# Rotary partner rows by transfers within SBUF, and a projection begun on six of eight chunks

## The chip, the cores and the metric

The kernel runs on the eight NeuronCores of one Trainium2 chip. Each core works on its own sample, and no core talks to another. Shared are the weights' values, not the memory traffic: each core loads its own copy. The metric is the device time in microseconds of the slowest core.

A core has TensorE (PE: matmuls, with its weight loads PEld), VectorE (DVE), ScalarE (ACT), GpSimd (POOL) and SyncE (SP). In this kernel POOL and SP issue all transfers, POOL those that convert float32 to bfloat16 on the way.

## The reference

One transformer layer with 1024 channels, run with the same weights for two kinds of tokens. A core has 1024 sample tokens (two blocks of 512, numbers 0 and 1) and 2 x 256 prompt tokens (block 2).

```
shift1, scale1, gate1, ... = split(silu(cond) @ w_ada + b_ada, 6)
h = rmsnorm(x, n1) * (1 + scale1) + shift1
xf, q, k, v = split(h @ w_in)              # 256 | 768 | 768 | 768
q, k = rmsnorm per head of 64              # six heads, two halves of 64 each
q, k = apply_axial_rope(q), (k)            # sample tokens only
o = softmax(q1 k1) v - lam * softmax(q2 k2) v       # per head, with 512 cached keys
x = x + gate1 * ([fourier(xf), rmsnorm(o)] @ w_out)
x = x + gate2 * conv_glu(rmsnorm(x) ...)   # 2816 channels
```

The rotary step pairs each channel with a partner 16 channels away: of every 32 channels, the first 16 and the last 16 change places,

```
rope_half(x): x1, x2 = split(x, 2); return [x1*cos - x2*sin, x2*cos + x1*sin]
```

so that a product with cos of the row itself and a product with (signed) sin of the partner row are added.

## The kernel before

Everything is held transposed, channels on the 128 partitions and tokens along the row. The program is written by hand for each engine: every engine has its own list, and semaphores with counted waits hold them together. No scheduler moves anything.

**The front.** x of a block comes in quarters of two chunks (128 channels a chunk, eight chunks). ScalarE squares them (`square_x`), TensorE sums them over channels (`sumsq1`, L507), ScalarE makes 1/rms by Ln and Exp (`rstd_of`, L903 and L905), VectorE multiplies (`norm1`, L1114), and VectorE and ScalarE apply scale and shift per chunk to give h in bfloat16 (`h_on_dve` L1124, `h_on_act` L916). The blocks come in the order 2, 0, 1. Scale and shift come from `w_ada` in eight pieces of 256 columns: four for the scale, then four for the shift (`ada_part`, L499, matmuls of 2 columns), each part evicted at once (`ada_mods`, L1100), and G1 made from the scale (L1105).

**The projection.** 42 units, each 128 output channels by 512 tokens, in the order of the table `order`; a unit is eight matmuls of 512 columns (`project`, L540). Step t issues project(t), then the work of earlier units. For a unit of q or k (`m >= 2`) the steps are:

- ScalarE squares it (L944), one matmul gives the mean square per head (`mean_square`, L549, at step u+1), ScalarE makes 1/rms (L951, L953), VectorE normalises (`normalised`, L1160, at step u+1).
- For sample tokens (24 units of the 42): POOL casts the row (L1442) and makes the product with cos (L1447); TensorE swaps partners with a permutation matrix (`rotate`, L556, at step u+3) into one PSUM bank; VectorE multiplies that with sin (L1171) and adds (L1174) (`roped`, at step u+3).

Four PSUM banks hold the units' outputs in turn; project(u) waits until the unit four before it has left its bank. At twelve steps (`T_V`) TensorE also does one value tile: eight matmuls of 256 and eight of 512 columns (L620, L622). The normalisation of block 1 (`norm1(2, ...)`) is put into VectorE's list at steps 8 to 11 (`xn1_at`), and unit 16 is the first to use it.

**The queues.** POOL issues its loads early, in the order x of block 0, the scale pieces, the shift pieces, half of w_in, the rotary table, the other half, x of block 1, further w_in. SP issues constants, and during the projection the stores of new keys (L1549) and values (L1555); at the end it stores y (L1568).

**The seam.** Attention begins with score units; unit 2 of them waits for all 36 normalised q/k units and for all 24 products with sin, since its PSUM bank held the rotated rows (`pair_free`):

```
elif n == 2:
    h.wait_ge(qn_ok, 36)
    h.wait_ge(t2_ok, 24)
```

Of the kernel before, what the change touches and what calls it, by code (L numbers as in the profile page):

```python
# [24 lines left out]
def build_nc():  # L25
# [31 lines left out]
    with es:  # L57
# [74 lines left out]
        t1_r = [carve(R0 + 98592 + i * 2048, [128, 512]) for i in range(2)]  # L132
        t2_b = carve(R0 + 129408, [128, 512])
# [79 lines left out]
        fu_mm, fu_eva, fu_evd = sem("fu_mm"), sem("fu_eva"), sem("fu_evd")  # L213
        fs_mm, fs_b, fs_t, fs_ok = sem("fs_mm"), sem("fs_b"), sem("fs_t"), sem("fs_ok")
        f2_mm, f2_eva, f2_evd = sem("f2_mm"), sem("f2_eva"), sem("f2_evd")
# [38 lines left out]

        def last_unit(g):

            return max(u for u in range(NU) if order[u][0] // 4 == g)
# [5 lines left out]
        pj_banks = (2, 4, 0, 1)  # L263
# [4 lines left out]
        def h_count(parts, i, k):  # L268

            return sum(len(p) for p in parts[:i]) + sum(1 for c_ in parts[i] if c_ <= k)  # L270
# [221 lines left out]
        def pe_program(h):  # L492
            def ada_part(j, slots, landed, bk):
                for qq in range(4):
                    h.wait_ge(landed[qq], 16)
                    for c2 in range(2):
                        c = 2 * qq + c2
                        for k in range(8):
                            ins = h.matmul(bank(bk, 2, 2 * c), slots[qq][:, k, c2 * 128:(c2 + 1) * 128], sT[:, k, :], start=(k == 0), stop=(k == 7))  # L499
                    ins.then_inc(ada_mm, 1)  # L500

            def sumsq1(i, q):
                if i == 2:
                    h.wait_ge(ada_ev, 2)
# [10 lines left out]
            ada_part(1, wa0[0:4], d_wa0[0:4], 6)  # L515
            ada_part(0, wa0[4:8], d_wa0[4:8], 7)


            def project(u):
# [7 lines left out]
                if u == 0:  # L527
                    h.wait_ge(ln1_ok, 2)
                if u >= 4 and order[u - 4][0] < 2:
                    h.wait_ge(xf_cp, xf_no[u - 4] + 1)  # L530
                if u >= 4 and order[u - 4][0] >= 2:
                    h.wait_ge(qn_ok, qk_no[u - 4] + 1)
                for k in range(8):
                    if u in first_unit:
                        i = first_unit.index(u)
                        if k in h_dve[i]:
                            h.wait_ge(h_d, h_count(h_dve, i, k))
                        else:
                            h.wait_ge(h_a, h_count(h_act, i, k))
                    ins = h.matmul(bank(pj_banks[u % 4]), win_slots[g][:, k, mc * 128:(mc + 1) * 128], hT[:, k, b * 512:(b + 1) * 512],  # L540
                                   start=(k == 0), stop=(k == 7))
                ins.then_inc(pj_mm, 1)
# [82 lines left out]
            for t in range(T_END):  # L625
# [11 lines left out]
                if is_rope(t - 3):  # L637
                    rotate(t - 3)
# [4 lines left out]
            def pair_free(n):  # L643
# [10 lines left out]
                else:  # L654
                    for what, k, bk in slots[n - 3][1]:
# [10 lines left out]
                        else:  # L666
                            h.wait_ge(ada_ev, 2 + k + 1)
# [219 lines left out]
        def act_program(h):  # L887
# [19 lines left out]
            def h_on_act(i, q0, q1):  # L907
                b = n1_blocks[i]
                cnd = 0 if b < 2 else 1
                if i == 0:  # L910
                    h.wait_ge(s_G, 1)
                    h.wait_ge(ada_ev, 2)
# [6 lines left out]
            for i in range(2):  # L919
                for q in range(4):  # L920
                    square_x(i, q)
                rstd_of(i)
            h.wait_ge(s_pre, 5)
            h.activation(out=lam_t[:, 2:4], in_=lam_t[:, 0:2], func=AF.Exp).then_inc(s_cexp, 1)
            h_on_act(0, 0, 4)
            h_on_act(1, 0, 4)


            def squared(u):
                m, b = order[u]  # L930
                h.wait_ge(pj_mm, u + 1)
                src_ = bank(pj_banks[u % 4])
                if m < 2 and b == 1:
                    h.wait_ge(xr_ok, 1)
                    h.activation(out=xh[:, m:m + 1], in_=bank(pj_banks[u % 4], 1), func=AF.Copy).then_inc(xh_ok, 1)
# [138 lines left out]
        def dve_program(h):  # L1074
# [59 lines left out]
            for i in range(2):  # L1134
                for q in range(4):
                    h_on_dve(i, q)
# [556 lines left out]
```

## Time and profile before

| | us |
|---|---|
| median of three runs (742.61 to 748.05) | 743.28 |
| the profiled execution's own time | 743.58 |
| its span, slowest core (core 6) | 742.5 |
| TensorE busy | 675.8 |
| VectorE / ScalarE / GpSimd busy | 387.4 / 351.1 / 138.7 |
| share of TensorE in the chain that ended last | 78% |

The span has these parts: loading and normalising to 54 us, the projection to 183, attention with the Fourier part and the output projection to about 410, the FFN to the end. Times of rows count from the start of the span. An engine's busy time says how much it did; what an engine waited for is in brackets behind a row of the timeline, and is inferred from semaphores: where the engine named had long been done, it was something else. Matmuls overlap: one of 512 columns is listed with 0.38 us, while the next starts 0.216 us after it.

### The profile page before, as it was taken

The numbers are of one execution on the slowest core, as the hardware profiler recorded it, in microseconds if no ns is written. First come the engines' busy times: TensorE is split into PE (matmuls) and PEld (weight loads), VectorE is DVE, ScalarE is ACT, GpSimd is POOL, SyncE is SP. The second block draws the span as 40 slices with busy tenths as digits, with TensorE's granted clock in tenths as the row PEclk, the third lists the DMA queues.
The fourth block names the chain that finished last, engine by engine and source line by source line (L and its number), as shares of the span: only waits on it lengthen the run. The fifth ranks groups of instructions, "written<-read, shape, count | busy, mean of one in ns | idle before, by whom it ended". The sixth has DMA issues, their size and how long they took to land.

```text
span 742.5 us, 13815 instructions; the slowest of 8 cores (735.3 to 742.5 us)
## 1 busy us (share of the span) xinstructions
PE 675.8 (91%) x4752; PEld 349.1 (47%) x4810; DVE 387.4 (52%) x714; ACT 351.1 (47%) x452; POOL 138.7 (19%) x186
## 2 busy tenths in 40 slices
PE   1429799999998899999999999999999999999998
PEld 0114344544665666767544444444444444444443
DVE  0253745667588865656687655555565545111111
ACT  1426745666878998999555432333323232000000
POOL 6002135656211322321131001101110000000000
PEclk9999999999999999999999999999999999999999
DMA  8999921700799143531259313233322222311111
GB/s 214 170 195 224 192 60 36 135 16 15 129 218 239 14 76 58 80 65 31 114 79 172 77 30 48 40 55 57 58 43 43 40 40 40 95 57 57 57 57 57
DMA packets 29603, 64.69 MB, mean 87 GB/s; under 512 B 5344, under 2 KB 12896, under 8 KB 28384
## 3 DMA queue, kind: packets, MB, share of 16 engines
q0 software_dynamic: 20640, 50.34, 37.8%
q1 hardware_dynamic: 8896, 13.46, 5.3%
q8 instruction: 42, 0.69, 0.4%
q14 instruction: 25, 0.20, 0.1%
HBM read 93.15 MB, written 9.44 MB: 138 GB/s over the span
## 4 chain that ended last, share of the span: by engine, by line
PE 78%; DVE 8%; DMA 6%; issue 4%; ACT 3%; POOL 1%; DVEq 0%; ACTq 0%; POOLq 0%
PE ps_all L883 15%; PE ps_all L845 14%; PE ps_all L834 14%; PE ps_all L540 9%; PE ps_all L727 9%; DMA arena<-w_ada 6%; PE ps_all L706 5%; PE ps_all L622 3%; PE ps_all L793 2%; PE ps_all L690 2%; PE ps_all L620 1%; ACT arena L1017 1%; DVE arena L1313 1%; PE ps_all L549 1%; DVE arena L1124 1%
## 5 line engine op out<-in xcount | busy, mean ns | idle before, releaser
L1017 ACT ACTIVATE arena<-ps_all 128x1024 bf16<-128x1024 f32 x156 | 149.9, 1028 | 19.0 <-PE ps_all L707 18.3
L883 PE MATMUL ps_all<-arena 128*128 128x512 bf16 x518 | 113.6, 379 | 0.5
L845 PE MATMUL ps_all<-arena 128*128 128x512 bf16 x496 | 111.8, 379 | 1.2 <-DVE arena L1391 0.8
L834 PE MATMUL ps_all<-arena 128*128 128x512 bf16 x492 | 111.6, 379 | 1.4 <-DVE arena L1326 0.7
L727 PE MATMUL ps_all<-arena 128*128 128x129 bf16 x1248 | 90.9, 220 | 0.7 <-issue 0.2
L540 PE MATMUL ps_all<-arena 128*128 128x512 bf16 x330 | 82.5, 394 | 4.8 <-DVE arena L1124 4.3
L727 PEld LDWEIGHTS ps_all<-arena 128*128 128x128 bf16 x1248 | 71.6, 97 | 24.2 <-issue 22.6
L883 PEld LDWEIGHTS ps_all<-arena 128*128 128x128 bf16 x528 | 51.6, 98 | 62.4 <-issue 0.3
L845 PEld LDWEIGHTS ps_all<-arena 128*128 128x128 bf16 x504 | 49.3, 98 | 60.4 <-issue 1.2
L834 PEld LDWEIGHTS ps_all<-arena 128*128 128x128 bf16 x504 | 49.3, 98 | 60.4 <-issue 1.2
L1071 ACT ACTIVATE arena<-arena 128x1536 f32<-128x1536 f32 (+1 forms) x22 | 31.3, 1424 | 84.4 <-DVE arena L1394 75.6
L1405 DVE SCALAR_TENSOR_TENSOR arena<-ps_all,mods,arena 128x512 f32<-128x512 f32 x24 | 18.0, 751 | 93.2 <-PE ps_all L883 93.2
L706 PE MATMUL ps_all<-arena 64*128 64x256 bf16 x312 | 53.9, 272 | 8.5 <-ACT arena L1017 4.9
L1398 DVE TENSOR_TENSOR arena<-arena,ps_all 128x512 bf16<-128x512 f32 x63 | 39.6, 683 | 37.5 <-ACT arena L1071 37.5
L1387 DVE SCALAR_TENSOR_TENSOR arena<-ps_all,vec,arena 128x1023 f32<-128x1023 f32 x22 | 28.2, 1282 | 58.6 <-ACT arena L1068 55.9
L540 PEld LDWEIGHTS ps_all<-arena 128*128 128x128 bf16 x336 | 33.7, 101 | 46.6 <-issue 10.9
L707 PE MATMUL ps_all<-arena 64*128 64x256 bf16 x312 | 54.3, 275 | 0.2 <-issue 0.2
L1063 ACT ACTIVATE arena<-ps_all,vec 128x1024 f32<-128x1024 f32 x22 | 26.5, 1202 | 48.5 <-PE ps_all L834 48.5
L1160 DVE SCALAR_TENSOR_TENSOR arena<-ps_all,vec,arena 128x512 f32<-128x512 f32 (+1 forms) x36 | 26.9, 748 | 30.2 <-ACT arena L953 30.0
L1516 POOL DMA_DIRECT2D arena<-w_gate x19 | 10.3, 545 | 165.9 <-PE ps_all L845 153.3
L1447 POOL TENSOR_TENSOR arena<-arena 128x512 f32<-128x512 f32 x24 | 34.9, 1455 | 0.0
L944 ACT ACTIVATE arena<-ps_all 128x512 bf16<-128x512 f32 x36 | 21.5, 597 | 28.3 <-PE ps_all L540 27.7
(154 smaller groups left out, 802.4 us busy)
## 6 DMA issues: line engine op xcount, KB each, us to landing
arena<-w_ada POOLq DMA_DIRECT2D x24, 512.0 KB, 11.5
arena<-xT POOLq DMA_DIRECT2D x3, 2048.0 KB, 11.8
yT<-arena SPq DMA_DIRECT2D x24, 256.0 KB, 2.0
arena<-w_gate POOLq DMA_DIRECT2D x22, 256.0 KB, 4.0
arena<-w_up POOLq DMA_DIRECT2D x22, 256.0 KB, 4.8
arena<-w_down POOLq DMA_DIRECT2D x8, 704.0 KB, 8.1
arena<-xT POOLq DMA_DIRECT2D x8, 512.0 KB, 36.5
arena<-w_in POOLq DMA_DIRECT2D x3, 1024.0 KB, 35.1
```

The costliest lines, as they stand in the source:

```text
L540: ins = h.matmul(bank(pj_banks[u % 4]), win_slots[g][:, k, mc * 128:(mc + 1) * 128], hT[:, k, b * 512:(b + 1) * 512], start=(k == 0), stop ...
L706: h.matmul(bank(pr[0], 256, 256 * jj), kt[0:64, :], q[0:64, :], start=True, stop=True)
L707: ins = h.matmul(bank(pr[1], 256, 256 * jj), kt[64:128, :], q[64:128, :], start=True, stop=True)
L727: ins = h.matmul(o_region(c, qb), E[:, c, jj * 256 + qb * 128:jj * 256 + (qb + 1) * 128], v_tile(g, 2 * j + jj, half), start=first and jj ...
L834: ins = h.matmul(bank(ffn_bank(f, b)), wg(f)[:, k, :], hT[:, k, b * 512:(b + 1) * 512], start=(k == 0), stop=(k == 7))
L845: ins = h.matmul(bank(ffn_bank(f, 3 + b)), wu(f)[:, k, :], hT[:, k, b * 512:(b + 1) * 512], start=(k == 0), stop=(k == 7))
L883: ins = h.matmul(bank(down_bank(j)), wd[d_][:, f, :], uT[:, f, b * 512:(b + 1) * 512], start=(f == 0), stop=(f == NFC - 1))
L1017: h.activation(out=E.rearrange("p c n -> p (c n)"), in_=ps_all[:, pr[0] * 512: pr[0] * 512 + 1024], func=AF.Exp, scale=0.125).then_inc(e_o ...
L1071: h.activation(out=t1[:, 0:cols], in_=t1[:, 0:cols], func=AF.Silu).then_inc(si_ok, 1)
L1387: h.scalar_tensor_tensor(out=t1[:, 1:1024], in0=gs[:, 0:1023], scalar=w0, in1=t1[:, 1:1024], op0=ALU.mult, op1=ALU.add).then_inc(cv_ok, 1)
L1398: h.tensor_tensor(out=uT[:, f, b * 512:(b + 1) * 512], in0=t1[:, b * 512:(b + 1) * 512], in1=bank(ffn_bank(f, 3 + b)), op=ALU.mult).then_i ...
L1447: h.tensor_tensor(out=t1_r[w % 2], in0=qn_r[w % 2], in1=cosT[:, b * 512:(b + 1) * 512], op=ALU.mult).then_inc(t1_ok, 1)
```

## The change

Two things are changed.

1. **Partners.** The first six rotary units keep the matmul. For the 18 from unit 16 on (`T_D = 16`) SP swaps the rows: eight transfers of 16 partitions per unit, from one SBUF buffer to another, in float32. Cast and permutation matmul of these units are gone. There are four buffers each for the rows and for the partners (`qn_x`, `rq_x`, in the place of x of block 1), and `roped` of these units moves from step u+3 to u+4.
2. **The front.** Scale and shift pieces come in turn, and each quarter of scale, shift and G1 is evicted by itself. After three quarters TensorE does chunks 0 to 5 of units 0 to 3; chunks 6 and 7 follow the last quarter. The first half of w_in moves ahead of the last two w_ada pieces, and the first half of the second w_in group ahead of x of block 1. Units 4 and 5 get two more banks (6 and 7). The small lambda work moves behind h on VectorE and ScalarE, and two of the four quarters of block 1's normalisation move one step later (`xn1_at`).

```diff
-        sq1_at = [(2, 0, 5), (2, 1, 6), (2, 2, 7), (2, 3, 7)]
+        sq1_at = [(2, 0, 6), (2, 1, 7), (2, 2, 7), (2, 3, 7)]
         rstd1_at = {8: 2}
-        xn1_at = {8: (2, 0, 1), 9: (2, 1, 2), 10: (2, 2, 3), 11: (2, 3, 4)}
+        xn1_at = {8: (2, 0, 1), 9: (2, 1, 2), 11: (2, 2, 3), 12: (2, 3, 4)}
...
-        pj_banks = (2, 4, 0, 1)
+        pj_banks = (2, 4, 0, 1, 6, 7)
+        def pj_bank(u):
+            return pj_banks[u] if u < 6 else (0, 1, 2, 4)[(u - 6) % 4]
...
-            ada_part(1, wa0[0:4], d_wa0[0:4], 6)
-            ada_part(0, wa0[4:8], d_wa0[4:8], 7)
+            for q in range(4):
+                ada_columns(q)
+                if q == 2:
+                    h.wait_ge(d_win[0], 16)
+                    h.wait_ge(ln1_ok, 2)
+                if 2 <= q < 3:
+                    for u in range(4):
+                        project_columns(u, 0 if q == 2 else 2 * q, 2 * q + 2)
...
-                if is_rope(t - 3):
+                if by_matmul(t - 3):
                     rotate(t - 3)
...
+            for q in range(4):
+                ada_mods(q)
+                h.wait_ge(s_G, q + 1)
+                h_on_dve(0, q)
+                h_on_dve(1, q)
...
-                h.wait_ge(rot_mm, w + 1)
+                if by_matmul(u):
+                    h.wait_ge(rot_mm, w + 1)
+                else:
+                    h.wait_ge(d_rq[w % 4], 128 * ((w - w_first) // 4 + 1))
...
-                if is_rope(t - 3):
+                if by_matmul(t - 3):
                     roped(t - 3)
+                if by_transfer(t - 4):
+                    roped(t - 4)
...
+            def partners(u):
+                w = rope_no[u]
+                h.wait_ge(qn_ok, qk_no[u] + 1)
+                if w >= w_first + 4:
+                    h.wait_ge(qk_ok, w - 3)
+                for p0 in range(0, 128, 16):
+                    p1 = p0 + 16 if p0 % 32 == 0 else p0 - 16
+                    h.dma_start(out=rq_x[w % 4][p1:p1 + 16, :], in_=qn_x[w % 4][p0:p0 + 16, :]).then_inc(d_rq[w % 4], 16)
```

On TensorE, the first rows of its list, before (`ada_part` is L499, `project` L540, `mean_square` L549):

```order
L507 MATMUL ps_all<-arena,cbf 128x512 x16
L499 MATMUL ps_all<-sT,arena 128x2 x128
L540 MATMUL ps_all<-arena 128x512 x16
L549 MATMUL ps_all<-arena,cbf 128x512
L540 MATMUL ps_all<-arena 128x512 x8
```

and now (`ada_columns` is L525, `project_columns` L552, `mean_square` L587):

```order
L533 MATMUL ps_all<-arena,cbf 128x512 x16
L525 MATMUL ps_all<-sT,arena 128x2 x96
L552 MATMUL ps_all<-arena 128x512 x24
L525 MATMUL ps_all<-sT,arena 128x2 x32
L552 MATMUL ps_all<-arena 128x512 x4
L587 MATMUL ps_all<-arena,cbf 128x512
L552 MATMUL ps_all<-arena 128x512 x2
```

24 of the first 32 projection matmuls stand ahead of the last quarter of scale and shift.

On VectorE, the normalisation of block 1 among units 8 to 12, before (`norm1` L1114, chunks of h L1124, `normalised` L1160, `roped` L1171 and L1174):

```order
L1114 TENSOR_TENSOR arena<-arena 128x1024
L1124 TENSOR_SCALAR arena<-arena,G1,mods 128x512 x2
L1160 SCALAR_TENSOR_TENSOR arena<-ps_all,vec,arena 128x512
L1114 TENSOR_TENSOR arena<-arena 128x1024
L1124 TENSOR_SCALAR arena<-arena,G1,mods 128x512 x2
L1160 SCALAR_TENSOR_TENSOR arena<-ps_all,vec,arena 128x512
L1114 TENSOR_TENSOR arena<-arena 128x1024
L1124 TENSOR_SCALAR arena<-arena,G1,mods 128x512 x2
L1171 TENSOR_TENSOR arena<-ps_all,arena 128x512
L1174 TENSOR_TENSOR arena<-arena 128x512
L1160 SCALAR_TENSOR_TENSOR arena<-ps_all,vec,arena 128x512 x2
```

(from the second quarter on), and now (L1146, L1156, L1205, L1219 and L1222):

```order
L1146 TENSOR_TENSOR arena<-arena 128x1024
L1156 TENSOR_SCALAR arena<-arena,G1,mods 128x512 x2
L1205 SCALAR_TENSOR_TENSOR arena<-ps_all,vec,arena 128x512 x2
L1146 TENSOR_TENSOR arena<-arena 128x1024
L1156 TENSOR_SCALAR arena<-arena,G1,mods 128x512 x2
L1219 TENSOR_TENSOR arena<-ps_all,arena 128x512
L1222 TENSOR_TENSOR arena<-arena 128x512
L1205 SCALAR_TENSOR_TENSOR arena<-ps_all,vec,arena 128x512
L1146 TENSOR_TENSOR arena<-arena 128x1024
L1156 TENSOR_SCALAR arena<-arena,G1,mods 128x512 x2
```

The last quarter now stands behind the rotary products of unit 9 and behind unit 11; the third behind unit 10.

On SP, the stores of the projection, before (keys L1549, values L1555):

```order
L1546 DMA arena<-c_dfts 128x4096
L1555 DMA nv<-arena 128x6x128 x2
L1549 DMA nkT<-arena 128x512 x2
L1555 DMA nv<-arena 128x6x128 x2
L1549 DMA nkT<-arena 128x512 x4
```

and the end of that stretch now, from the store of the third key on (keys L1600, partners L1615):

```order
L1600 DMA nkT<-arena 128x512
L1615 DMA arena<-arena 16x512 x24
L1600 DMA nkT<-arena 128x512
L1615 DMA arena<-arena 16x512 x56
L1600 DMA nkT<-arena 128x512 x2
```

144 transfers of 16 rows are new on this queue; the last 56 are those of units 33 to 39, and the last two key stores stand behind them.

## Rows read from the trace of the kernel before

**Rows 1.** Stretches: busy us (count) of PE, PEld, DVE, ACT, POOL; PEclk, DMA, GB/s.
```profile
93.20:98.60 5.40, 5.18 (x17) 2.08 (x18) 2.23 (x4) 1.95 (x4) 2.51 (x3) 0.68 0.18 44
...
107.00:183.00 76.00, 75.63 (x386) 37.97 (x391) 46.84 (x69) 45.79 (x80) 44.17 (x45) 1.00 0.26 51
```
**Rows 2.** The chain of waits, first 130 us: start, us, what.
```profile
7.46 41.91 DMA arena<-w_ada
```
**Rows 3.** Waits of TensorE (total, times, longest); single transfers to landing.
```profile
PE ps_all L499 <- DMA arena<-w_ada: 10.3, 4, 3.1
...
L1419 POOL DMA_DIRECT2D arena<-w_in x1: 902/902/902, 8.0 to 8.0; - x1
...
DMA to landing us min/median/max: 45.7/45.7/45.7
...
L1423 POOL DMA_DIRECT2D arena<-xT x4: 558/560/563, 10.3 to 11.9; - x4
...
DMA to landing us min/median/max: 54.3/55.8/57.4
...
L1424 POOL DMA_DIRECT2D arena<-w_in x1: 898/898/898, 12.4 to 12.4; - x1
...
DMA to landing us min/median/max: 59.9/59.9/59.9
```
**Rows 4.** Timeline, 50 to 65 us: start, us, engine, line, operation.
```profile
50.51 4.34 ACT L916 ACTIVATE arena<-arena,mods,G 128x512 bf16<-128x512 f32 x6 [18.01 <-DVE mods L1100]
...
50.54 4.65 DVE L1124 TENSOR_SCALAR arena<-arena,G,mods 128x512 bf16<-128x512 f32 x10 [0.18 <-DVE mods L1100]
...
54.41 6.03 PE L540 MATMUL ps_all<-arena 128*128 128x512 bf16 x15 [4.33 <-DVE arena L1124]
...
62.53 0.60 ACT L944 ACTIVATE arena<-ps_all 128x512 bf16<-128x512 f32 x1
...
64.47 0.60 ACT L944 ACTIVATE arena<-ps_all 128x512 bf16<-128x512 f32 x1
```
**Rows 5.** Timeline of VectorE, 77 to 93 us.
```profile
77.67 1.23 DVE L1114 TENSOR_TENSOR arena<-arena 128x1024 f32<-128x1024 f32 x1 [4.99 <-ACT arena L905]
...
84.83 2.05 DVE L1124 TENSOR_SCALAR arena<-arena,G,mods 128x512 bf16<-128x512 f32 x2
...
91.09 1.40 DVE L1160 SCALAR_TENSOR_TENSOR arena<-ps_all,vec,arena 128x512 f32<-128x512 f32 x2
```
**Rows 6.** Timeline of TensorE, 92 to 99 us.
```profile
92.89 0.38 PE L556 MATMUL ps_all<-arena,cbf 128*128 128x512 bf16 x1 [3.03 <-POOL arena L1442]
93.25 3.01 PE L540 MATMUL ps_all<-arena 128*128 128x512 bf16 x8
...
98.82 0.38 PE L556 MATMUL ps_all<-arena,cbf 128*128 128x512 bf16 x1
```
**Rows 7.** Timeline of TensorE, steady projection.
```profile
121.40 0.38 PE L556 MATMUL ps_all<-arena,cbf 128*128 128x512 bf16 x1
...
121.61 1.89 PE L540 MATMUL ps_all<-arena 128*128 128x512 bf16 x8
```
**Rows 8.** Stores and a load on SP's queue: issue ns, then landing.
```profile
L1568 SPq DMA_DIRECT2D yT<-arena x24: 332/332/336, 631.3 to 740.5; - x24
...
DMA to landing us min/median/max: 2.0/2.0/6.8
...
L1542 SPq DMA_DIRECT2D dftp<-c_dftp x1: 533/533/533, 50.5 to 50.5; - x1
```
**Rows 9.** Timeline, end of the projection.
```profile
175.64 1.89 PE L540 MATMUL ps_all<-arena 128*128 128x512 bf16 x8
...
179.82 0.75 DVE L1160 SCALAR_TENSOR_TENSOR arena<-ps_all,vec,arena 128x512 f32<-128x512 f32 x1 [0.19 <-ACT arena L953]
...
182.56 0.38 PE L549 MATMUL ps_all<-arena,cbf 128*128 128x512 bf16 x1
...
185.74 0.27 PE L706 MATMUL ps_all<-arena 64*128 64x256 bf16 x1 [1.43 <-DVE arena L1160]
```

More of the change, by code:

```diff
@@ L132, in build_nc @@
         t1_r = [carve(R0 + 98592 + i * 2048, [128, 512]) for i in range(2)]
+        qn_x = [carve(16384 + i * 2048, [128, 512]) for i in range(4)]
+        rq_x = [carve(24576 + i * 2048, [128, 512]) for i in range(4)]
         t2_b = carve(R0 + 129408, [128, 512])
@@ L253, in is_rope, with by_matmul, by_transfer @@
             return is_qk(t) and order[t][1] < 2
+        T_D = 16
+        def by_matmul(t):
+            return is_rope(t) and t < T_D
+        def by_transfer(t):
+            return is_rope(t) and t >= T_D
+        w_first = rope_no[T_D]
         def last_unit(g):
@@ L492, in pe_program, with ada_columns @@
         def pe_program(h):
-            def ada_part(j, slots, landed, bk):
-                for qq in range(4):
-                    h.wait_ge(landed[qq], 16)
+            def ada_columns(q):
+                if q > 0:
+                    h.wait_ge(ada_ev, 2 * q)
+                for slot, bk in ((q, 6), (4 + q, 7)):
+                    h.wait_ge(d_wa0[slot], 16)
                     for c2 in range(2):
-                        c = 2 * qq + c2
                         for k in range(8):
-                            ins = h.matmul(bank(bk, 2, 2 * c), slots[qq][:, k, c2 * 128:(c2 + 1) * 128], sT[:, k, :], start=(k == 0), stop=(k == 7))
+                            ins = h.matmul(bank(bk, 2, 2 * (2 * q + c2)), wa0[slot][:, k, c2 * 128:(c2 + 1) * 128], sT[:, k, :], start=(k == 0), stop=(k == 7))
                     ins.then_inc(ada_mm, 1)
             def sumsq1(i, q):
-                if i == 2:
-                    h.wait_ge(ada_ev, 2)
+                if i == 2 and q == 0:
+                    h.wait_ge(xf_cp, 1)
                 h.wait_ge(sq1_ok, 4 * i + q + 1)
@@ L514, in pe_program, with project_columns @@
                     sumsq1(i, q)
-            ada_part(1, wa0[0:4], d_wa0[0:4], 6)
-            ada_part(0, wa0[4:8], d_wa0[4:8], 7)
+            def project_columns(u, k0, k1):
+                m, b = order[u]
+                g, mc = m // 4, m % 4
+                for k in range(k0, k1):
+                    if u in first_unit:
+                        i = first_unit.index(u)
+                        if k in h_dve[i]:
+                            h.wait_ge(h_d, h_count(h_dve, i, k))
+                        else:
+                            h.wait_ge(h_a, h_count(h_act, i, k))
+                    ins = h.matmul(bank(pj_bank(u)), win_slots[g][:, k, mc * 128:(mc + 1) * 128], hT[:, k, b * 512:(b + 1) * 512],
+                                   start=(k == 0), stop=(k == 7))
+                return ins
+            for q in range(4):
[6 more added lines that the diff above has]
+                        project_columns(u, 0 if q == 2 else 2 * q, 2 * q + 2)
             def project(u):
@@ L526, in project @@
                     h.wait_ge(d_win1b, 16)
[L527 to L542, printed above, removed]
+                v = bank_user(u)
+                if v >= 0 and order[v][0] < 2:
+                    h.wait_ge(xf_cp, xf_no[v] + 1)
+                if v >= 0 and order[v][0] >= 2:
+                    h.wait_ge(qn_ok, qk_no[v] + 1)
+                if u == 4:
+                    h.wait_ge(ada_ev, 8)
+                project_columns(u, 6 if u < 4 else 0, 8).then_inc(pj_mm, 1)
             def mean_square(u):
```

126 lines of the change are left out of this document (68 added, 58 removed).

## The prediction

> **What bounds the kernel now.** I read the stretches first, then the chain of waits, then the engines one by one where the chain leaves TensorE. The projection from 107 to 183 us is TensorE's: 75.63 of 76.00 us busy [rows 1]. So a matmul taken out of that stretch is time, as long as nothing else becomes late. Three places of the first 190 us are not bound by TensorE, and the change touches all of them.
>
> First, the start: the chain is one transfer of the `w_ada` pieces until 49.4 us [rows 2]; the first w_in columns land behind them at 8.0 + 45.7 = 53.7 us [rows 3], and the first projection starts at 54.41 us although the VectorE scaling had begun at 50.54 [rows 4]. The trace names VectorE as releaser; the landing at 53.7 fits better. Second, the normalisation of block 1: VectorE begins it at 77.67 us and works its list off without a gap, so unit 11 is normalised only at 91.09 [rows 5]. Its rotation matmul runs at 92.89 after 3.03 us of idle, and the next projection takes 3.01 us [rows 6], where one normally takes 8 x 0.216 = 1.73; the granted clock of 93.2 to 98.6 is 0.68 [rows 1], between the levels of 2.4 and 1.2 GHz. Third, the seam to attention: the last mean-square matmul starts at 182.56, and the third score unit waits until 185.74 for the normalised unit 41 [rows 9].
>
> **Part 1, the front.** The w_in columns now go ahead of the last two w_ada pieces. TensorE waits 10.3 us for the last four pieces [rows 3] and works some 0.57 on each, so a piece takes (10.3 + 4 x 0.57)/4 = 3.1 us. So w_in, which reads as many bytes, lands at about 46.7 and the last piece at about 53; the sum of bytes up to there is the same. TensorE then does 24 of the first 32 matmuls early. The group at 54.41 has 15 in 6.03 us [rows 4]: twelve at 0.43 and then 0.216; so 24 take 12 x 0.43 + 12 x 0.216 = 7.8 us, to 54.6. Behind them stand the last 32 small matmuls (1.1), their eviction and G1 (0.5), and the last two chunks: VectorE 2 x 0.47 (4.65/10), ScalarE 2 x 0.72 (4.34/6) [rows 4], and the lambda exponential, which ScalarE now does after them (0.2). ScalarE's first square then comes at about 58.3. The first four units need only 8 matmuls together from there, so ScalarE's pace of 1.94 us a unit (62.53 to 64.47) sets them: the second square follows 0.5 behind, the fourth at 58.8 + 2 x 1.94 = 62.7 against 64.47 [rows 4]: **1.8 us** earlier, not the 5 that 24 matmuls suggest.
>
> The x of block 1 moves behind another w_in half. Its last quarter lands at 11.9 + 57.4 = 69.3 now, and the half behind it at 12.4 + 59.9 = 72.3 [rows 3]; exchanged, x lands at 72.3. With 1.8 us of gain, its square is due at 72.8. So it just fits, and a larger gain at the start would stop there. VectorE begins block 1 at 75.9 instead of 77.67.
>
> VectorE's list there is 13.42 us from 77.67 to unit 11 at 91.09 [rows 5]. One quarter of the block (1.32 for the product, 0.91 for two chunks) goes behind unit 11: 2.2 us. Unit 10 now comes directly behind unit 9 and must wait for its own 1/rms from ScalarE, which I put at 0.6 us. Unit 11 then starts at 75.9 + 13.4 - 2.2 + 0.6 = 87.7, 3.4 us earlier; at 86.7 if the one pair of chunks that takes 2.05 us now [rows 5] runs at 1.00 like its like. Then VectorE still has unit 11 (0.7), the moved quarter (2.2), unit 12 (0.7), the two products of unit 11's rotary (1.4) and unit 13 (0.75) before the rotation of unit 13 can run: 5.8, and a cast of 0.7, at 94.2 against 98.82 [rows 6]: **4.6 us** for the front. TensorE reaches that point sooner, unless its clock falls behind the wait for unit 11, which is then some 2 us instead of 3.03; a fall costs 1.3 us per projection (3.01 - 1.73). Ends: 1.5 (ScalarE's 1.8 alone, and a little of the clock) and 6.2 (no wait for ScalarE, chunks at 1.00).
>
> **Part 2, eighteen rotations off TensorE.** From one rotation to the next matmul is 0.21 us (121.40 to 121.61) [rows 7]; the 18 lie in the stretch where TensorE never idles: 18 x 0.216 = **3.9 us**. That GpSimd loses 18 casts costs and gives nothing, since TensorE waits there for none of them. The rotary products come one step later; a step is 1.95 us, with values 4.55, and three steps at least 8.45, against 8 issues and a landing of about 5.1. That covers it, except at the end.
>
> **Part 3, what the transfers cost.** SP issues 144 transfers of 16 rows. An issue of 128 rows takes 0.332 us and lands in 2.0 [rows 8]; nothing in the trace has 16 rows, nor both ends in SBUF. I add 0.05 between two issues and take 0.38 us, 3.04 per unit, 55 us for 18 units. The bounds: 0.25, if few rows are cheaper, and 0.53, the load of dftp beside a busy memory [rows 8]. The place where it counts is the last seven units, 33 to 39, which come in eight steps. A unit is ready 4.9 us after TensorE starts the next one (175.64 to 179.82 and 0.75) [rows 9]. From the start of unit 34 to the end E of the last mean square TensorE needs 8 x 1.95 + 3 x 2.6 + 0.2 = 23.6 us, so the seven begin on SP at E - 18.6, and 56 issues of c end at E - 18.6 + 56c. Landing 2.0, product 0.75, 0.25 to the score: E - 15.6 + 56c. Without them the third score stands at E + 3.0 (182.78 to 185.74) [rows 9]. With c = 0.38: E + 5.7, **2.7 us late**. The wait for all 24 first products, which is kept, passes this on in full: the scores behind it are TensorE's own order. The floor is 1.4, for c up to 0.36, since the product now comes behind unit 41 and a copy of 0.69; for c = 0.42 it is 4.9. A store lands in up to 6.8 us when memory is busy [rows 8], as it is while the two caches load near unit 22; a unit may then come late for VectorE by 3 us, but TensorE asks for its bank 3.5 us or more later, so I cost it at nothing.
>
> **Sum.** 4.6 + 3.9 - 2.7 = 5.8 us, off the profiled execution's 743.58: **737.8**. That execution lies 0.3 above the median 743.28. The FFN behind is TensorE alone and shifts as it is.
>
> A rule speaks against Part 3: the Trainium skill, "DMA: Bandwidth & Descriptors", section "Rules for kernel authors", says that transfers under 64 KB are mostly overhead and should be put together. These are 32 KB each. By that rule the queue, not the bytes, sets the end, which is the third rival; the SP row at 0.332 agrees that an issue has its price, and no run here yet shows one this small.
>
> **The rivals.**
> (a) Everything cheap: SP at 0.36 or less (floor 1.4) and the front at its upper end: 6.2 + 3.9 - 1.4 = 8.7, **734.9**. For it: an eighth of the rows may issue faster; against: the 24 stores of 128 rows are all at 0.332 to 0.336 [rows 8], which looks like a fixed cost.
> (b) The front gives most of it back: x of block 1 lands after 72.3, since SP's two constants, issued at 50 us before, now load beside it; or the clock falls again: 1.5 + 3.9 - 2.7 = 2.7, **740.9**. For it: the landing has 0.5 us to spare in my count.
> (c) SP becomes the bound, the slower side. Then all 18 units queue. From unit 19 to E TensorE needs 23 x 1.95 + 10 x 2.6 + 0.2 = 71 us, so unit 18 is ready at E - 66, the last transfer is issued at E - 66 + 144c + 3 (3 for the other stores), and the third score stands at E - 60 + 144c. It eats the other gains of 8.5 when that is E + 11.5: c = 0.50. At 0.58 (the 0.53 row and its 0.05) it is E + 23.5, 20.5 late, minus 8.5: 12 slower, **755.6**. Against: the 24 rows at 0.332.
> (d) The change doesn't take the matmuls away: excluded, since the order shows 18 fewer.
>
> **Chances.** Forecast 0.46, (a) 0.26, (b) 0.17, (c) 0.11. The range for 8 in 10 reaches from a little below (a), 733.5, over (b) to the mild end of (c) at c = 0.50, 743.5. One per cent is 7.4 us, which is about what a measurement of this kernel tells from no change. Faster by more: (a) for the most part and the lower edge of the forecast, 0.30; slower by more needs c above 0.55: 0.08; within: 0.62.
>
> **What would show it.** Part 1: ScalarE's first square near 58.3, block 1 begun near 75.9, unit 13's rotation near 94.2 and no stretch at 0.68. Part 2: the steps from unit 18 on 1.95 apart, TensorE still without idle. Part 3: SP issues 0.38 apart, and third score about 5.7 us behind the last mean square. It is wrong if TensorE idles in the projection for the partners, if SP's issues are 0.5 or more, or if the seam is no later than now.

## The result, and the profile after

The changed kernel takes **773.51 us** (median of four runs, 773.07 to 774.56) against 744.5 for the kernel before (four runs): a ratio of 1.041 (95% interval 1.0388 to 1.0428). Forecast were 737.8, in a range of 733.5 to 743.5. The kernel became 29 us slower, and the sign was that of rival (c), to which 0.11 had been given, with 755.6.

The profiled execution takes 773.64, its slowest core (core 2) 772.6. Its page, where the costs changed; a group is out<-in, count, busy us, mean ns, then the idle time ahead of it and who ended most of it:

```profile
PE 66%; SPq 11%; DVE 7%; DMA 6%; issue 6%; ACT 3%; POOL 1%; DVEq 0%; ACTq 0%; POOLq 0%
...
L552 PE MATMUL ps_all<-arena 128*128 128x512 bf16 x329 | 88.5, 414 | 17.4 <-DVE arena L1205 10.9
...
L744 PE MATMUL ps_all<-arena 64*128 64x256 bf16 x312 | 54.9, 276 | 19.2 <-DVE arena L1219 8.3
...
L1219 DVE TENSOR_TENSOR arena<-arena 128x512 f32<-128x512 f32 x18 | 12.8, 712 | 49.6 <-DMA arena<-arena 49.6
```

SP's queue is now 11% of the chain, in which it had no part worth a line. VectorE waits 49.6 us for partner rows (L1219), and behind it TensorE waits 10.9 us for normalised units (L1205) before it can project (L552), and 8.3 more at the scores (L744).

The same stretches as [rows 1], from the windows (busy us of PE, PEld, DVE, ACT, POOL, then the granted clock):

```profile
107.00:183.00 76.00, 65.33 (x297) 30.67 (x301) 34.34 (x52) 38.40 (x68) 22.44 (x22) 0.91 0.45 89
183.00:215.00 32.00, 14.94 (x79) 7.31 (x79) 13.22 (x20) 11.40 (x18) 7.98 (x8) 0.74 0.25 63
```

TensorE, 75.63 of 76.00 us busy before, has 65.33, at 0.91 instead of full clock. What it waits for stands on SP, whose timeline (start, length, count) is full from 109 to 211; its longest gap is 1.4 us, at 133, and all gaps over 0.3 make 2.8:

```profile
109.34 16.57 SPq L1615 DMA_DIRECT2D arena<-arena  x24
126.00 0.54 SPq L1600 DMA_DIRECT2D nkT<-arena  x1
...
158.45 15.56 SPq L1615 DMA_DIRECT2D arena<-arena  x24
174.12 0.52 SPq L1600 DMA_DIRECT2D nkT<-arena  x1
174.79 35.67 SPq L1615 DMA_DIRECT2D arena<-arena  x56
```

The line of the transfers (ns min/median/max, first and last start; then issue to landing). An issue is the time that SP spends on handing one transfer over; the transfer lands when its data has arrived:

```profile
L1615 SPq DMA_DIRECT2D arena<-arena x144: 507/589/1657, 109.3 to 209.9; - x144
...
DMA to landing us min/median/max: 1.9/2.0/8.2
```

An issue takes 0.589 us against the 0.332 of [rows 8], and 56 in a row come 35.67/56 = 0.637 apart. A unit's eight issues are thus 5.1 us, and the 18 units with the stores between them take 101 (109.3 to 210.6); the sum of rival (c) gave TensorE 71 for them. The landing is the 2.0 us that was expected, at the median; the longest is 8.2.

TensorE at the front, after a wait in the projection, and at the seam:

```profile
45.98 7.88 PE L552 MATMUL ps_all<-arena 128*128 128x512 bf16 x23 [4.41 <-DMA arena<-w_in]
...
89.38 0.59 PE L594 MATMUL ps_all<-arena,cbf 128*128 128x512 bf16 x1 [2.70 <-POOL arena L1493]
89.76 3.25 PE L552 MATMUL ps_all<-arena 128*128 128x512 bf16 x8
...
95.00 0.38 PE L594 MATMUL ps_all<-arena,cbf 128*128 128x512 bf16 x1
...
177.83 3.56 PE L552 MATMUL ps_all<-arena 128*128 128x512 bf16 x8 [2.81 <-DVE arena L1205]
...
198.61 0.38 PE L587 MATMUL ps_all<-arena,cbf 128*128 128x512 bf16 x1
...
204.00 0.37 PE L744 MATMUL ps_all<-arena 64*128 64x256 bf16 x1 [4.58 <-DVE arena L1205]
212.86 0.37 PE L744 MATMUL ps_all<-arena 64*128 64x256 bf16 x1 [8.25 <-DVE arena L1219]
```

Two stretches of it, with the granted clock behind the busy times:

```profile
89.76:95.00 5.24, 5.24 (x19) 2.14 (x19) 3.67 (x5) 1.75 (x3) 2.05 (x3) 0.74 0.32 83
177.83:181.40 3.57, 3.57 (x9) 1.30 (x10) 1.24 (x3) 1.27 (x2) 1.27 (x1) 0.52 0.25 55
```

On this core the front went nearly as drawn: first projection at 45.98, unit 13's rotation at 95.00 against 98.82 [rows 6]. But the wait ahead of unit 11's rotation, 3.03 us before, is still 2.70, and the clock is still lowered behind it (0.74). Of the eight cores this holds for four, where the projection takes 2.50 to 3.50; on the other four it takes 1.89 behind a wait as long (2.65 to 2.70). Before, six of the eight were slowed, behind 3.03 to 3.07. Later, a projection behind a wait of 2.81 us takes 3.56 instead of 1.89, at a clock of 0.52, about the lower level of 1.2 GHz. The last mean square starts at 198.61 (182.56 before) and the third score 14.25 us behind it, at 212.86 (185.74 before): **27.1 of the 30 us are there by the third score.** The rest lies in the slowest core rather than behind the third score: the mean of the eight cores' spans grows from 740.9 to 768.7, 27.9 us, and the slowest stands 3.9 above that mean now, 1.7 before.

**A measure for the experiments.** The start of the first values matmul of the stage (V, 99.04 us on the slowest core before), of the last mean square (M) and of the third score (S) were read on each of the eight cores. Up to V only the front acts; V to S holds all that the transfers do. Before, V to M is 83.5 us and M to S 3.2 on every core, to 0.02; so this measure tells one us from none where the whole time doesn't. Means of eight cores:

| kernel | time | V | V to M | M to S |
|---|---|---|---|---|
| before | 743.58 | 96.9 | 83.5 | 3.2 |
| changed | 773.64 | 94.4 | 102.2 | 14.3 |
| e1, front alone | 743.47 | 97.2 | 83.8 | 3.2 |
| e2, half the bytes | 775.76 | 95.6 | 102.3 | 14.2 |
| e3, 128 rows of 64 columns | 775.51 | 94.9 | 105.2 | 14.4 |
| e4, one transfer a unit | 745.06 | 95.0 | 83.1 | 4.9 |
| e5, no transfer | 741.17 | 96.0 | 79.9 | 4.9 |
| e6, split over SP and GpSimd | 757.0 | 95.5 | 90.3 | 7.0 |
| e7, source in DRAM | 759.62 | 95.7 | 88.6 | 10.5 |
| e8, five units | 745.14 | 95.4 | 85.6 | 3.2 |
| e9, smaller wait at the seam | 775.35 | 94.0 | 102.3 | 10.7 |
| e10, e4 with late caches | 750.27 | 93.8 | 79.9 | - |
| e11, e6 with late caches | 753.2 | 94.6 | 80.9 | - |
| e12, last seven units | 757.67 | 94.3 | 87.3 | 15.3 |
| e13, changed with late caches | 776.63 | 94.4 | 99.2 | - |
| e14, six units, split | 744.61 | 95.3 | 83.9 | 3.9 |

Runs that a second, slower state of the chip disturbed are left out: times of e1, e8 and e14 are medians of the 9, 7 and 10 others, the rest those of one execution.

### The profile page after: what moved, and what is told of

Read it like the earlier page. It is cut to its first block, busy times and chain, and to the rows that moved or that the text cites. A ratio compares the mean times of both kernels' runs of the same rounds, so it can differ in the third digit from the quotient of the medians.

```text
span 772.6 us, 13910 instructions; the slowest of 8 cores (765.0 to 772.6 us)
## 1 busy us (share of the span) xinstructions
PE 684.2 (89%) x4734; PEld 350.7 (45%) x4792; DVE 389.5 (50%) x723; ACT 352.1 (46%) x452; POOL 124.0 (16%) x168
## 4 chain that ended last, share of the span: by engine, by line
PE 66%; SPq 11%; DVE 7%; DMA 6%; issue 6%; ACT 3%; POOL 1%; DVEq 0%; ACTq 0%; POOLq 0%
PE ps_all L921 15%; PE ps_all L883 14%; PE ps_all L872 14%; SPq L1615 11%; PE ps_all L765 9%; DMA arena<-w_in 5%; PE ps_all L744 5%; PE ps_all L552 3%; PE ps_all L831 2%; PE ps_all L728 2%; ACT arena L1056 1%; DVE arena L1363 1%; DMA arena<-arena 1%; DVE arena L1274 1%; DVE arena L1260 1%
## 5 line engine op out<-in xcount | busy, mean ns | idle before, releaser
L921 PE MATMUL ps_all<-arena 128*128 128x512 bf16 x518 | 113.6, 379 | 0.5
L883 PE MATMUL ps_all<-arena 128*128 128x512 bf16 x496 | 111.8, 379 | 1.2 <-DVE arena L1441 0.8
L872 PE MATMUL ps_all<-arena 128*128 128x512 bf16 x492 | 111.6, 379 | 1.4 <-DVE arena L1376 0.7
L552 PE MATMUL ps_all<-arena 128*128 128x512 bf16 x329 | 88.5, 414 | 17.4 <-DVE arena L1205 10.9
L765 PE MATMUL ps_all<-arena 128*128 128x129 bf16 x1248 | 92.6, 223 | 1.8 <-issue 1.0
L744 PE MATMUL ps_all<-arena 64*128 64x256 bf16 x312 | 54.9, 276 | 19.2 <-DVE arena L1219 8.3
L1110 ACT ACTIVATE arena<-arena 128x1536 f32<-128x1536 f32 (+1 forms) x22 | 31.3, 1424 | 84.8 <-DVE arena L1444 75.6
L552 PEld LDWEIGHTS ps_all<-arena 128*128 128x128 bf16 x336 | 34.5, 105 | 63.7 <-issue 32.7
L1437 DVE SCALAR_TENSOR_TENSOR arena<-ps_all,vec,arena 128x1023 f32<-128x1023 f32 x22 | 28.2, 1283 | 58.3 <-ACT arena L1107 55.2
L745 PE MATMUL ps_all<-arena 64*128 64x256 bf16 x312 | 55.4, 279 | 0.0
L1498 POOL TENSOR_TENSOR arena<-arena 128x512 f32<-128x512 f32 x24 | 30.6, 1277 | 70.6 <-DVE arena L1205 40.5
L744 PEld LDWEIGHTS ps_all<-arena 64*128 64x128 bf16 x312 | 20.4, 94 | 41.4 <-issue 33.1
L1219 DVE TENSOR_TENSOR arena<-arena 128x512 f32<-128x512 f32 x18 | 12.8, 712 | 49.6 <-DMA arena<-arena 49.6
```

What stands on the lines that cost most here:

```text
L552: ins = h.matmul(bank(pj_bank(u)), win_slots[g][:, k, mc * 128:(mc + 1) * 128], hT[:, k, b * 512:(b + 1) * 512], start=(k == 0), stop=(k = ...
L744: h.matmul(bank(pr[0], 256, 256 * jj), kt[0:64, :], q[0:64, :], start=True, stop=True)
L745: ins = h.matmul(bank(pr[1], 256, 256 * jj), kt[64:128, :], q[64:128, :], start=True, stop=True)
L765: ins = h.matmul(o_region(c, qb), E[:, c, jj * 256 + qb * 128:jj * 256 + (qb + 1) * 128], v_tile(g, 2 * j + jj, half), start=first and jj ...
L872: ins = h.matmul(bank(ffn_bank(f, b)), wg(f)[:, k, :], hT[:, k, b * 512:(b + 1) * 512], start=(k == 0), stop=(k == 7))
L883: ins = h.matmul(bank(ffn_bank(f, 3 + b)), wu(f)[:, k, :], hT[:, k, b * 512:(b + 1) * 512], start=(k == 0), stop=(k == 7))
```

## The experiments

Each sought the cause of the loss. Theory 1: the price of an issue on SP, times 144, makes SP the bound. Theory 2: what is moved, not how often it is issued. Theory 3: the later product and its waits cost, queue or not. Theory 4: the front. Theory 5 came later: the transfers land late beside the loads of the two caches.

**e1, the front alone.**

```diff
-        T_D = 16
+        T_D = NU
-        w_first = rope_no[T_D]
+        w_first = NU
```

> All 24 rotations stay matmuls of cast rows, the front of the change stays: Part 1 alone. Theory 1 (the price of an issue on SP makes SP the bound): the whole loss is in the transfers, so this runs at 743.6 less the 3.8 us by which unit 13's rotation came earlier, 738.5 to 741, third score some 3 us behind the last mean square as before. Theory 2 (what the transfers move, not how many there are): the same. Theory 4 (the front, or the clock behind it, has its part in the loss): 748 or more.

Measured: 743.47, a ratio of 0.9982 (0.9969 to 0.9995). So the loss lies in the transfers, theory 4 falls; but the front gives 1.3 us of the time (0.4 to 2.3), not 3.8, and the 738.5 to 741 that were expected are missed. On core 6 of this execution, the slowest:

```profile
49.32 6.83 PE L552 MATMUL ps_all<-arena 128*128 128x512 bf16 x24 [3.29 <-DMA arena<-w_in]
55.98 0.94 PE L525 MATMUL ps_all<-sT,arena 128*128 128x2 bf16 x32
```
```profile
59.44 1.18 ACT L983 ACTIVATE arena<-ps_all 128x512 bf16<-128x512 f32 x2
...
63.94 0.58 ACT L983 ACTIVATE arena<-ps_all 128x512 bf16<-128x512 f32 x1
```

The w_in columns land 3.3 us later than in the execution of the changed kernel (45.98), and the fourth square at 63.94 is 0.5 earlier than before [rows 4] instead of 3.0 (61.45 there). On the eight cores the first projection starts at 47.8 on average here, at 45.2 in the changed kernel: 2.6 apart, as V is (97.2 and 94.4). Up to there the code is the same. So the landing, which differs from core to core and from one execution to the next, sets when the front ends. Rival (b)'s wait for the x of block 1 is seen too, 1.9 us on one core and 0.2 to 0.4 on four. Over the 15 executions with this front the first projection starts at 45.8 on average (42.5 to 49.3 on the single cores), and V moves with it nearly one for one (0.97 us per us over these 120 cores). V is 95.1 on average (93.8 to 97.2 for the means of one execution), against 96.9 in the one of before.

**e2, e3, e7 and e4: what an issue's price depends on.** All change the line of the transfer; e4 also drops its loop and counts one landing a unit instead of eight:

```diff
-                    h.dma_start(out=rq_x[w % 4][p1:p1 + 16, :], in_=qn_x[w % 4][p0:p0 + 16, :])
+ e2                 h.dma_start(out=rq_x[w % 4][p1:p1 + 16, 0:256], in_=qn_x[w % 4][p0:p0 + 16, 0:256])
+ e3                 h.dma_start(out=rq_x[w % 4][:, c0:c0 + 64], in_=qn_x[w % 4][:, c0:c0 + 64])
+ e7                 h.dma_start(out=rq_x[w % 4][p1:p1 + 16, :], in_=c_rope[p0:p0 + 16, 0, 0:512])
+ e4 (once a unit)   h.dma_start(out=rq_x[w % 4], in_=qn_x[w % 4])
```

> The 144 transfers stay, each carries 256 of its 512 columns (16 KB); the products of the other columns are made with old rows. Theory 1 (price per issue): SP's issues stay at 0.59 us and 0.64 apart, 768 to 774 in all. Theory 2 (price per byte, SBUF to SBUF): issues 0.30 to 0.35 apart and most of the 30 us back, 740 to 750.

> Again 8 transfers a unit and the same bytes, but each carries 128 rows of 64 columns instead of 16 rows of 512; the rows are not exchanged. Theory 1 in the form that any issue of this kind costs 0.6: 768 to 776. Rival 1b (the 16 rows make the issue dear, 128 rows cost 0.33 as in the stores of y): issues 0.38 apart, third score near E + 6, 738 to 744. Theory 2: no change, 770 to 776.

> The same 144 transfers of 16 rows and 32 KB on SP, but read from the rotary table in DRAM instead of the units' rows in SBUF (so the partners are not the right rows). Theory 1 (any issue in a row on SP has this price): issues at 0.59, 0.64 apart, 768 to 776. Rival 1c (both ends in SBUF make it dear): issues at 0.33 to 0.40 and the time at 742 to 750.

> One transfer of 128 rows a unit, straight, so that the rows are not exchanged: the same bytes in 18 issues instead of 144. Theory 1: SP has 18 issues of at most 0.6, no queue, third score 4 to 5 us behind the last mean square, 735 to 740. Theory 2: 256 KB take as long as eight times 32 KB, 5 us each, and SP or its ring still ends last: 765 to 775. Theory 3 (the product one step later, with the wait of the third score for all of them, is what costs): 750 or more even here.

The issues, in the order e2, e3, e7, e4:

```profile
L1615 SPq DMA_DIRECT2D arena<-arena x144: 507/589/2257, 112.1 to 212.9; - x144
```
```profile
L1614 SPq DMA_DIRECT2D arena<-arena x144: 464/601/1937, 109.1 to 214.7; - x144
```
```profile
L1615 SPq DMA_DIRECT2D arena<-c_rope x144: 311/420/1428, 113.7 to 195.3; - x144
```
```profile
L1613 SPq DMA_DIRECT2D arena<-arena x18: 464/465/1521, 111.3 to 180.7; - x18
```

Half the bytes: 0.589, as before to the nanosecond, and 775.76; 128 rows instead of 16: 0.601. So theory 2 and rival 1b fall: neither bytes nor rows set the price of an issue in a row. The place of the source does: 0.420 from DRAM, and V to S falls from 116.5 to 99.0. (Theory 1 had expected 0.59 here too; that was wrong. The time, 759.62, lies between what the two expected.) What stands ahead matters too. In the changed kernel the first of a unit's eight issues takes 0.507, also right behind a key store, and the next ones 0.589; e4's issues, 128 rows each and alone, take 0.465. The key stores tell the same: 0.344 in e1, where SP is otherwise idle, 0.518 in the changed kernel, but 0.371 in e7, where loads from DRAM stand ahead of them:

```profile
L1600 SPq DMA_DIRECT2D nkT<-arena x6: 332/344/345, 123.3 to 184.8; - x6
```
```profile
L1600 SPq DMA_DIRECT2D nkT<-arena x6: 370/518/542, 126.0 to 211.2; - x6
```
```profile
L1600 SPq DMA_DIRECT2D nkT<-arena x6: 363/371/1137, 125.8 to 196.3; - x6
```

So the price has two parts that [rows 8] could not show: SBUF at both ends, and a place behind issues of that kind. A place in the queue alone is not enough, since the same store on the same queue is dear behind transfers within SBUF and cheap behind loads. Why is not shown. (The load of 0.533 in [rows 8], alone and from DRAM, doesn't fit this and stays unexplained.)

e4 takes the queue away, and 28 of the 29 us come back. But at 745.06, where 735 to 740 were expected, it isn't faster than the front alone: V to M is 83.1, not the 79.9 that 18 fewer matmuls make.

**e5, no transfer: Part 2 and the floor of Part 3 by themselves.**

```diff
-                    h.wait_ge(d_rq[w % 4], 128 * ((w - w_first) // 4 + 1))
+                    h.wait_ge(qn_ok, v + 1)
-                ... in0=bank(5) if by_matmul(u) else rq_x[w % 4], ...
+                ... in0=bank(5) if by_matmul(u) else qn_x[w % 4], ...
...
-                            + [(u + 1.6, "r", u) for u in range(NU) if by_transfer(u)])
```

> Neither rotation nor transfer for the 18 units: the product with the sine takes the unit's own rows, one step later as in the change. This is Part 2 by itself, with a free transfer. In the kernel before the last mean square starts 83.53 us after the first values matmul of the stage, on every core, and the third score 3.18 us behind it. Theory of Part 2 (TensorE is the bound of the stage): 83.53 less 18 x 0.216 = 79.6 us, third score 4.4 to 4.9 behind, 740 to 742 in all. Rival (VectorE's or GpSimd's list is right behind TensorE's): 81.5 or more.

Last mean square and third score on core 0, one of eight that agree to 0.02:

```profile
178.05 0.38 PE L587 MATMUL ps_all<-arena,cbf 128*128 128x512 bf16 x1
...
182.95 0.27 PE L744 MATMUL ps_all<-arena 64*128 64x256 bf16 x1 [3.15 <-DVE arena L1220]
```

V to M is 79.86 on every core: 83.78 (e1) less 3.92, which is 18 x 0.218. M to S is 4.90 instead of 3.18. So Part 2 holds to a few hundredths, theory 3 falls but for the floor, and the floor is 1.7. A transfer that cost nothing at all would be worth 3.9 - 1.7 = 2.2 us.

**e6, e10, e11 and e13: the queue and the caches.** e6 gives three of a unit's eight issues to GpSimd; e10, e11 and e13 are e4, e6 and the changed kernel with the two cache loads behind the projection:

```diff
+        SP_ROWS, POOL_ROWS = range(0, 80, 16), range(80, 128, 16)
```
```diff
-                if t == 22:
-                    ...
-                    h.dma_start(out=kT_cache, in_=ck).then_inc(d_ck, 16)
-                    ...
             h.wait_ge(pj_mm, NU)
+            h.dma_start(out=kT_cache, in_=ck).then_inc(d_ck, 16)
+            h.dma_start(out=V_cache[:, :, :, 0:128], in_=cv...).then_inc(d_vc, 16)
```

> All 144 transfers of 16 rows stay, but five of a unit's eight are issued by SP and three by GpSimd. Theory 1 (SP's queue is the loss): SP has 90 issues at 0.64, 58 us in a stage of 72, and keeps up; GpSimd has 54 at about 0.55, 30 us beside the 28 that it has there: 743 to 750. Theory 2 (the 144 movements themselves, whoever issues them): 765 to 775. Rival: GpSimd takes SP's place and its cosine products come late: 750 to 765.

> One transfer of 128 rows a unit as in e4, and the two caches loaded behind the projection instead of beside it; attention then starts later for want of them, so only the projection is read. Theory 5 (the waits that e4 had in the projection are the landings of 8 to 11 us beside the caches): no idle, and the last mean square 79.9 us behind the first values matmul, as with no transfer at all. Rival: 81.5 to 85 as in e4.

> The transfers split over SP and GpSimd as in e6, the caches again behind the projection; only the projection is read. Theory 5: 80 to 83 us from the first values matmul to the last mean square, against 88 to 93 in e6. Rival 6 (VectorE comes to a unit's partners two steps after its rows are ready, 3.9 to 6.5 us, and five issues of 0.64 with a landing of 2.0 take as long): 86 to 91 still.

> The change as it is, 144 issues on SP, with the two caches loaded behind the projection; only the projection is read. Theory 1 (SP's queue by itself: 144 issues at 0.64 and six key and value stores between them, some 95 us, from the first unit that is ready, 12 us behind the first values matmul, against 72 that TensorE needs): still 94 to 101 us from the first values matmul to the last mean square, against 100 to 103 with the caches beside it. Rival (the caches are the larger part of the loss): under 90.

Where a step of VectorE's list has products of both kinds, e6, e8, e11, e12 and e14 put those with transferred partners first; the changed kernel puts them last.

e6 stays at 757.0, above what theory 1 expected: the same 144 movements cost 16 us less from two queues, but still some. (The Trainium skill, "DMA: Bandwidth & Descriptors", section "Rules for kernel authors", says that spreading transfers over issuing engines only saves issue time. The run agrees: issue time was what was short here, and 757.0 stand against 773.6.) What is left shows in e4, whose queue is short. Two of its 18 transfers, issued at 125.6 and 129.0 us while the caches load, and VectorE's wait for them:

```profile
L1613 SPq DMA_DIRECT2D arena<-arena x2: 471/996/1521, 125.6 to 129.0; - x2
...
DMA to landing us min/median/max: 8.2/9.5/10.9
```
```profile
136.67 0.69 DVE L1219 TENSOR_TENSOR arena<-arena 128x512 f32<-128x512 f32 x1 [6.05 <-DMA arena<-arena]
```

They land in 8.2 and 10.9 us instead of 2.3. With the caches out of the way V to M falls to 79.85 on every core in e10, and in e11 to 79.9 to 82.9: theory 5 holds, rival 6 falls. So does, but for 1.1 us on average, the rival written down for e6, that GpSimd's cosine products come late, since e11 has the same split. (In these the scores wait for the caches, so their whole time says nothing.) In e13, with all issues on SP, 99.2 remain: the queue alone costs 99.2 - 79.9 = 19.4 us inside the projection, the caches 102.2 - 99.2 = 3.0. (These are means of one execution each, whose cores spread over 3 to 4 us.)

**e12, the last seven units alone: Part 3's own sum.** A list of units takes the place of the bound T_D, with counters by kind:

```diff
-        T_D = 16
+        T_R = (33, 34, 35, 36, 37, 38, 39)
```

> Transfers for the last seven units alone, 33 to 39, matmuls for the other 17: Part 3's own sum, without the queue from before and without the caches. With 0.64 us an issue the sum puts the third score at E - 15.6 + 56 x 0.64 = 20.2 us behind E, the last mean square of a TensorE that never waits, which is 83.8 - 1.5 = 82.3 us behind the first values matmul: 102.5 us from that matmul to the third score, against 86.7 before, and 757 to 760 in all. Rival (the queue of all 18 is needed for a loss): under 92 us and under 749.

```profile
158.99 37.02 SPq L1625 DMA_DIRECT2D arena<-arena  x56
```
```profile
182.85 0.38 PE L594 MATMUL ps_all<-arena,cbf 128*128 128x512 bf16 x1
...
189.79 0.37 PE L751 MATMUL ps_all<-arena 64*128 64x256 bf16 x1 [4.59 <-DVE arena L1213]
...
198.43 0.37 PE L751 MATMUL ps_all<-arena 64*128 64x256 bf16 x1 [8.02 <-DVE arena L1228]
```

V to S is 102.6 on average, 102.5 expected; the time 757.67. So the sum of Part 3 was right in form for the third score, and its c was wrong; seven units are enough to lose 14 us. What it didn't hold is that TensorE waits already ahead of M: V to M is 87.3, where 82.3 would be without waits.

**e9, the wait of the third score.**

```diff
-                    h.wait_ge(t2_ok, 24)
+                    h.wait_ge(t2_ok, w_first)
```

> The change with one wait made smaller: the third score unit waits for the six products whose partners come from PSUM, not for all 24. Theory 1 (SP is late for every unit, and VectorE, which works its list in order, waits with it): unit 41's normalisation still stands behind unit 38's late partners, so the third score moves from 14.2 to some 6 us behind the last mean square, and the time to 764 to 769. Rival (the scores behind it wait for the same late keys anyway): 771 to 774.

The third score moves from 14.3 to 10.7 us behind the last mean square, less than expected, and the one run takes 775.35, no less than the changed kernel. My expectation missed; the rival's 771 to 774 is the nearer. Part of the 3.6 us is hidden by one core: the mean of the eight spans is 766.4, against 768.1 to 769.1 in the four runs of the changed kernel, but core 2 takes 774.3. So about two us come through; the scores behind the third give back the rest.

**e8 and e14: fewer units, for a kernel that beats both.**

```diff
+        T_R = (18, 20, 29, 31, 33)              # e8, all on SP
+        T_R = (29, 30, 31, 33, 34, 35)          # e14, split as in e6
```

> Transfers for five units only (18, 20, 29, 31 and 33: none while the two caches load, none of the last six), matmuls for the other 19. Theory 1 (an issue costs only where SP's queue stands): the last mean square 83.53 less 5 x 0.216 = 82.45 us behind the first values matmul, third score 3.2 behind that as in the kernel before, and 1.1 us under the front alone: 741 to 743. Theory 3 (each transfer costs a wait in VectorE's list, queue or not): five eighteenths of 30 us more than the front alone, 750 to 752.

> Six units by transfers split over SP and GpSimd (29, 30, 31, 33, 34 and 35: behind the caches, ahead of the seam), the other 18 by matmul. If a split and uncrowded transfer is hidden: 83.8 less 6 x 0.218 = 82.5 us from the first values matmul to the last mean square on every core, third score 3.2 behind it, and 1.3 us under the front alone: some 742. Rival 6 (VectorE's list reaches the partners before they land, as it did for unit 33 in e8): 83.5 to 86 us, and no better than the front alone.

Neither beats the kernel before: ratios of 1.0006 (0.9981 to 1.0031) and 1.0007 (0.9997 to 1.0016). V to M is 85.6 and 83.9, where 82.5 was hoped for. In e8 VectorE normalises unit 33 and comes to its partners two units later:

```profile
158.45 0.75 DVE L1213 SCALAR_TENSOR_TENSOR arena<-ps_all,vec,arena 128x512 f32<-128x512 f32 x1 [1.46 <-ACT arena L999]
...
163.00 0.68 DVE L1237 CAST arena<-ps_all 128x512 bf16<-128x512 f32 x1
167.05 0.69 DVE L1228 TENSOR_TENSOR arena<-arena 128x512 f32<-128x512 f32 x1 [3.37 <-DMA arena<-arena]
```

From the normalised rows at 159.2 to the wait there are 4.5 us; eight issues and a landing take 5.1 + 2.0, and the wait ends 7.9 us behind the rows. The matmul units behind wait with VectorE. The best of all versions with right rows is the front alone.

## Why the prediction was wrong

**The step that failed is the price of an issue in Part 3.** It took c = 0.38 from the nearest row, the y store, and it is 0.64. The bounds of c ended at 0.53, a load that stood alone (0.58 in rival (c)); no bound had both ends in SBUF or a row of issues. "The 24 rows at 0.332", which spoke against rival (c), were single issues with DRAM at one end. With c = 0.64 the sum for the tail gives what e12 measures, and rival (c)'s puts the third score at E - 60 + 144 x 0.64 = E + 32, the mechanism that came: measured is 102.2 + 14.3 - 79.9 = E + 36.6, of which 3.0 are the caches.

The loss, by kernels: the queue in the projection 19.4, the caches 3.0, the seam 14.3 - 4.9 = 9.4, together 31.8 of waits that e5 doesn't have. Against that stand e5's own gain, 86.7 - 84.8 = 1.9, and 2.5 of the front in this execution: 27.4. By the mean of eight cores the third score did move by 27.3; both come from the table, so this checks the adding, and the causes rest on e5 and e13.

**Part 1** was right in mechanism and too large in size. On the slowest core of the changed kernel the steps came close (ScalarE's first square 57.15 for 58.3, block 1 begun 75.32 for 75.9, unit 11 at 86.79 for 86.7 to 87.7, unit 13's rotation 95.00 for 94.2); of its signs one failed, since a stretch at a lowered clock stayed (0.74, above): the wait ahead of it was drawn as some 2 us and is 2.70. But the front alone moved the time by 1.3 us, not 4.6. The term that failed is the 98.82 that the gain was counted from. It was read on the slowest core of one execution, whose w_in lands late: its first projection starts at 54.41, where the mean of its eight is 52.6, and its V of 99.04 is 2.1 above theirs. The steps were then drawn with a landing at 46.7, near the 45.8 that the 15 executions give on average; on single cores it is 42.5 to 49.3, and what follows shifts with it. 4.6 less 2.1 leaves 2.5, V's own gain in this execution; over all 15 it is 1.8. The 1.3 is near the lower end, 1.5, that rival (b) was built on, and both of its conditions came in part: the x of block 1 cost 1.9 us on one core in e1 and little elsewhere, and the clock was still lowered behind the wait, on four cores here and on two in e1.

**Part 2** held: 3.92 us for 3.9. **The floor** of Part 3 was 1.7 for 1.4.

**Costed at nothing, and wrong:** that three steps, "at least 8.45", cover the transfers. VectorE's list has only two normalised units between a unit's rows and its partners, 4.5 us in e8, which is less than the 5.1 that the prediction itself gave for eight issues and a landing. And the late landings beside the caches: I took the store's 6.8 as the longest; they were 8 to 11 in e4, and TensorE idled 1.6 to 3.2 us in its projection, by core.

**The rule that was set against Part 3** pointed the right way: the Trainium skill, "DMA: Bandwidth & Descriptors", section "Rules for kernel authors", has transfers under 64 KB as mostly overhead. The trace agrees: halving the bytes in e2 changed nothing (0.589 both times), and one transfer of 256 KB in e4 is issued in less time (0.465) than each of eight of 32 KB (0.507 to 0.589).

Had c been right, the 5.8 us would still not have come: the best that the 18 transfers could give is 2.2 us (e5), beside the 1.3 of the front.

## What to carry to other kernels

Price a DMA issue by a row of its own kind, with the same memories at both ends and others ahead of it in the queue; where the trace has none, multiply the highest price of any issue, and more, by the count, and compare that with the time of the stage before anything else. An operation taken off a bound engine is worth its own time at most (here 18 x 0.218 us); ask what it would be worth if its substitute were free, and let that decide whether a risk on another queue is worth taking. An engine that works its list in order passes a late operand on to everything behind it.

## What was not expected of the hardware

An issue on SP from SBUF to SBUF takes 0.465 us alone (128 rows), 0.507 as the first of a unit's eight (16 rows) and 0.589 behind its like; from DRAM to SBUF 0.420 in a row; a store to DRAM 0.332 to 0.344 alone, 0.37 behind loads from DRAM and 0.52 behind transfers within SBUF. GpSimd's issue of the same transfer took 0.49 (e6). In a row, rows and bytes made no difference (0.589, 0.589, 0.601). About one issue in a hundred takes 1.3 to 2.7 us (94 of 8640 in ten kernels, eight cores each), for no reason that the trace shows.

A wait of TensorE can cost more than its length, when the granted clock is lowered behind it: a projection that follows 2.81 us of idle takes 3.56 us instead of 1.89, at a granted clock of 0.52; behind waits of 1.01 and 0.57 us, on the same core, it takes 1.89. The length of the wait alone doesn't settle it: behind 2.65 to 2.70 us at the front four of eight cores were slowed and four not. In the changed kernel V to M is 22.4 us longer than without transfers, but TensorE idles only 15.9 of them (means of eight cores); on the slowest core the granted clock is 0.91 from 107 to 183 us and 0.74 at the seam, 183 to 215.

A transfer within SBUF can land late beside loads from DRAM: beside the two caches a landing grew from 2.3 to 10.9 us in e4, and to 16.0 in e6 for one issued by GpSimd; with the caches loaded later (e10) the longest on eight cores is 4.6.
